# A key tile turned ahead of the query tile, and rotated right behind the maxima

**Trace summary.** How to read it: one execution, slowest core, us unless ns; L and a number is a source line. 1 busy time by engine, 2 the same in 40 slices (tenths; PEclk the granted TensorE clock), 3 DMA queues, 4 the chain that set the end, 5 groups by cost and what they waited for, 6 DMA issues and landing times.

```text
span 1485.6 us, 21505 instructions; the slowest of 8 cores (1474.8 to 1485.6 us)
## 1 busy us (share of the span) xinstructions
PE 1343.5 (90%) x8102; PEld 651.3 (44%) x8102; DVE 647.1 (44%) x1147; ACT 340.8 (23%) x596; POOL 55.0 (4%) x101
## 2 busy tenths in 40 slices
PE   0434599999999999999999999999999999999996
PEld 0212255665544445444444444444444444444442
DVE  0011466777676765842433222343112433222687
ACT  0100246655562017321000111000111000111332
POOL 2011000000000000000000000000000000000000
PEclk9967899999999999999999999999999999999998
DMA  9999998677769994499534434434434435329422
GB/s 187 206 203 204 210 167 134 121 127 131 163 139 204 228 179 84 85 164 164 98 57 78 93 57 79 91 58 85 85 58 91 79 57 96 75 57 159 126 86 85
DMA packets 23044, 180.02 MB, mean 121 GB/s; under 512 B 3168, under 2 KB 7520, under 8 KB 12448
## 3 DMA queue, kind: packets, MB, share of 16 engines
q0 software_dynamic: 15824, 155.42, 56.9%
q1 hardware_dynamic: 7120, 23.23, 4.8%
HBM read 311.26 MB, written 8.39 MB: 215 GB/s over the span
## 4 chain that ended last, share of the span: by engine, by line
PE 84%; DMA 7%; DVE 2%; issue 2%; another core or an unknown queue 2%; ACT 1%; POOL 0%; DVEq 0%; ACTq 0%; POOLq 0%
PE ps L456 40%; PE psd L456 38%; DMA regW<-w_in 3%; DMA regW<-w_ada 3%; PE ps L462 2%; DMA regW<-w_ff 1%; PE ps L619 1%; PE ps L469 1%; DVE regC L1087 1%; PE psd L598 1%; DVE regD L1087 0%; ACT regD L872 0%; PE ps L481 0%; PE ps L491 0%
## 5 line engine op out<-in xcount | busy, mean ns | idle before, releaser
L456 PE MATMUL ps<-regC,regW 128*128 128x512 bf16 (+1 forms) x1088 | 240.1, 378 | 1.7 <-DVE regC L1092 1.7
L456 PE MATMUL psd<-regC,regW 128*128 128x512 bf16 x1056 | 233.8, 379 | 1.9 <-DMA regW<-w_ff 1.4
L456 PEld LDWEIGHTS ps<-regC,regW 128*128 128x128 bf16 x1088 | 107.3, 99 | 129.2 <-issue 4.5
L456 PEld LDWEIGHTS psd<-regC,regW 128*128 128x128 bf16 x1056 | 102.9, 98 | 127.5 <-issue 4.3
L872 ACT ACTIVATE regD<-psd 128x512 f32<-128x512 f32 x65 | 38.8, 597 | 508.7 <-PE psd L456 508.7
L1087 DVE TENSOR_TENSOR regW<-regD 128x512 bf16<-128x512 f32 x64 | 44.3, 692 | 179.5 <-ACT regD L872 179.5
L456 PE MATMUL psd<-regW,regB 128*128 128x512 bf16 x496 | 117.2, 379 | 0.0
L456 PE MATMUL psd<-regW 128*128 128x512 bf16 x496 | 117.2, 379 | 0.0
L1087 DVE TENSOR_TENSOR regD<-ps,regD 128x512 f32<-128x512 f32 x82 | 56.5, 690 | 130.7 <-PE ps L456 129.2
L456 PE MATMUL ps<-regW 128*128 128x512 bf16 x464 | 109.6, 379 | 0.0
L456 PE MATMUL ps<-regW,regB 128*128 128x512 bf16 x464 | 109.6, 379 | 0.0
(11 more groups left out here) (145 smaller groups left out, 1394.3 us busy)
## 6 DMA issues: line engine op xcount, KB each, us to landing
regW<-w_ff POOLq DMA_DIRECT2D x31, 2048.0 KB, 14.6
regW<-w_ada POOLq DMA_DIRECT2D x23, 2048.0 KB, 24.5
regW<-w_in POOLq DMA_DIRECT2D x7, 2048.0 KB, 18.4
regA<-x_tm SPq DMA_DIRECT2D x8, 1024.0 KB, 24.7
regW<-w_out POOLq DMA_DIRECT2D x4, 2048.0 KB, 19.9
regC<-xT POOLq DMA_DIRECT2D x12, 640.0 KB, 37.4
y<-regA SPq DMA_DIRECT2D x7, 1024.0 KB, 3.9
regB<-xT POOLq DMA_DIRECT2D x4, 640.0 KB, 43.3
```

Of the source, the lines that this page charges most:

```text
L456: ins = te.matmul(out, lhsT=lhs, rhs=rhs, start=(first and i == 0), stop=(last and i == len(pairs) - 1))
```

**Old kernel.**

- time, median of 3 runs: 1489.73 us (1485.67 to 1490.89)
- time of the profiled execution: 1487.4 us
- span of its slowest core (core 3): 1485.6 us (all cores: 1474.8 to 1485.6)
- TensorE busy: 1343.5 us, 90% of the span
- VectorE busy: 647.1 us, 44%
- ScalarE busy: 340.8 us, 23%
- chain that ended last: TensorE 84%, DMA 7%, VectorE 2%, ScalarE 1%
- longest wait of TensorE for one releaser from 300 us to the end: 1.9 us

**Computes.**

```python
def latent_mixer(h, k_ctx, v_ctx, rope, w_in, sink, gln_g, gln_b, w_s, b_s, w_out):
    q, k, v, u, g = split_projection(h @ w_in)     # 1024 q, 256 k, 256 v, 1024 u, 1024 g columns
    q = axial_rope(q, rope)
    k = axial_rope(k, rope)
    attn = windowed_attention(q, k, v, k_ctx, v_ctx, sink)   # 8 q heads, 2 kv heads of 128
    gm = chunk_spatial_gate(u, g, gln_g, gln_b, w_s, b_s)
    return jnp.concatenate([attn, gm], axis=-1) @ w_out

def windowed_attention(q, k, v, k_ctx, v_ctx, sink):
    # block of 128 queries against 3 blocks of 128 keys and 256 context keys, one softmax
    ...

def reference(...):
    ...
    h = modulate(x, mod[:, 0], mod[:, 1])
    mix = latent_mixer(h, k_ctx, v_ctx, rope, *mixer_params)
    x = layer_norm(ALPHA * x + mod[:, 2] * mix, ln1_g[l], ln1_b[l])
    ff = squared_relu_mlp(modulate(x, mod[:, 3], mod[:, 4]), w_ff1[l], w_ff2[l])
    x = layer_norm(ALPHA * x + mod[:, 5] * ff, ln2_g[l], ln2_b[l])
```

**Patch.** On TensorE, k_flip stands ahead of q_flip in steps 4, 6 and 8, and no longer waits for ScalarE to have copied out the q tile that was turned in the same step. On VectorE, kv_take stands ahead of the q tile's rotation in steps 2, 4 and 6, right behind the maxima (and the divisors), and no longer behind that rotation. ScalarE keeps its order: q tile, then key tile.

```diff
--- before.py
+++ after.py
@@ -664,10 +664,9 @@
                         q_flip(*flipped)
                     elif k > 2:
                         te.wait_ge(*v_ot.at(k - 3))
+                        if k - 2 in KV_ROPE:
+                            k_flip(KV_ROPE[k - 2], PSB[5], 768)
                         q_flip(*flipped)
-                    if k - 2 in KV_ROPE:
-                        te.wait_ge(*s_qt.at(*flipped))
-                        k_flip(KV_ROPE[k - 2], PSB[5], 768)
                     if (c, t) in Q_ADA:
                         te.wait_ge(*v_rab.at("q", *Q_STEPS[k - 1]))
                         ada(Q_ADA[c, t], MAINS[(t + 1) % 2])
@@ -1277,11 +1276,11 @@
             for c, t in Q_STEPS:
                 k = q_step(c, t)
                 step_head(k, False)
+                if k in KV_ROPE:
+                    kv_take(KV_ROPE[k])
                 if (c, t) in Q_ADA:
                     ada_take(Q_ADA[c, t], MAINS[(t + 1) % 2])
                 q_rope(c, t, MAINS[t % 2])
-                if k in KV_ROPE:
-                    kv_take(KV_ROPE[k])
             for gi in range(16):
                 k = u_step(gi)
                 step_head(k, True)
```

**Forecast.** The prediction took TensorE to set the pace in the steps with q. Gains of 1.4 us (steps 4 and 5), 1.4 us (6 and 7) and 1.0 us (8), less 0.4 us, gave about 3.4 us: 1486.3 us, range 1482 to 1490 us.

**Outcome.** Change in run time: -0.4%.

The kernel with the change takes 1482.27 us (median of 10 runs, nine of them from 1481.66 to 1483.11) beside 1487.75 us of the kernel before (10 runs, 1485.67 to 1490.89): a ratio of 0.996, 95% interval 0.995 to 0.997, or 5.5 us less by the medians. In some runs, as in the tenth here with 1575.06 us, the cores of one half of the chip showed a lower granted clock and took longer; the medians count such runs, the ratios and their intervals leave them out. The gain is under half a per cent and clear of the noise.

A forecast was written before the change was run, and what follows sets the result against it.

The forecast's parts named there:

- the two waits: TensorE waits for ScalarE's q tile copy (steps 4, 6, 8; 3.2 us) and VectorE's output copy (steps 3, 5, 7; 1.7 us).
- That the two gains overlap: Steps 4 to 7: kv_take ends near 223.9 us, the q rotation begins where it did, the copy comes 1.4 us sooner.
- The size of the gain for a pair of steps: Some 1.4 us less for steps 4 and 5, and as much for steps 6 and 7.
- The tenths held back by ScalarE: ScalarE's copy freeing the exponentials' bank hardly comes sooner, hanging on unmoved maxima; perhaps 0.4 us off the sum.
- Step 8: Step 8 has no kv_take; some 1.0 us was to be won there.
- Nothing in steps 2 and 3: In steps 2 and 3 the change wins nothing.
- That no later stage swallows it: After the steps with q, no later wait is long enough to swallow the gain of about 3.4 us; it reaches the end.

The follow-up runs named there:

- the first comparison: The kernel with the whole change against the kernel before, 10 runs each: 1482.27 us beside 1487.75 us, ratio 0.996 (0.995 to 0.997).
- the second: The kernel with the whole change, unchanged, once more against the kernel before, on another chip: 1489.39 us beside 1494.39 us, ratio 0.9972 (0.9949 to 0.9996).

**Why the direction was right and the size too small.**

**The main cause.** The kernel became 4.5 us faster in six steps (ratio 0.996, interval 0.995 to 0.997, in the first comparison and 0.9972 in the second) because TensorE, which sets the pace there, lost two waits: that for ScalarE's copy of the q tile ahead of the key tile's transposes, about 1.05 us in each of steps 4, 6 and 8, and that for VectorE's copy of the turned output, about 0.7 us in each of steps 5 and 7, which became 0.6 us shorter. The time of the whole kernel fell by 5.5 us by the medians of the first comparison; the other 1.0 us is not explained. With TensorE's reordering alone the six steps went from 42.56 to 39.10 us (ratio 0.9966, interval 0.9954 to 0.9977); with VectorE's alone to 41.12 us (0.9983, interval 0.9974 to 0.9993); with both to 38.08 us.

The steps are six of those in which a q tile is projected (steps 3 to 8), each measured from the start of its scores to the start of the next step's, on a core without a stall there.

**Which waits, and that they are on the path: right.** The prediction took TensorE for the engine that sets the pace, and named the two waits, 3.2 us and 1.7 us in total. Both are gone on all eight cores, and the chain from 207 to 256 us, in which VectorE's rotations had 17.6%, now names VectorE in none of its larger shares.

**That the two gains overlap, since kv_take fits in VectorE's idle time only in part: right in kind, and smaller than forecast.** The prediction had the projection of step 4 end 1.1 us sooner, so that kv_take, VectorE's rotation of the key tile, would run past its end and the q rotation would begin where it did. It is so: kv_take began at 214.74 us, where the projection ended, and the q rotation at 216.21 us, 4.46 us after the scores opened, against 224.02 - 219.50 = 4.52 us before. The copy of the turned output then came 218.21 - 211.75 = 6.46 us after the scores of step 4 opened, where it had been 227.62 - 219.50 = 8.12 us. But what the overlap costs is little. The two waits of a pair of steps, 1.05 and 0.7 us, are 1.75 us, of which the prediction kept 1.4 us; 1.66 us was won. In all six steps TensorE's reordering alone saved 3.46 us, VectorE's alone 1.44 us and both 4.5 us, so 0.4 us was lost between them.

**The size of the gain for a pair of steps: too small.** The prediction put 1.4 us on steps 4 and 5, the 226.21 to 227.62 us of kv_take, and as much on 6 and 7. Measured from scores to scores, the pairs gained 7.00 + 6.68 - 5.94 - 6.08 = 1.66 us and 7.00 + 7.67 - 5.97 - 7.04 = 1.66 us. From the start of the q rotation to the copy behind it VectorE took 227.62 - 224.02 = 3.60 us before and takes 218.21 - 216.21 = 2.00 us now: taking kv_take out of this stretch saved 1.60 us and not 1.41, since the way from the start of the rotation's last operation to the next piece of work is also shorter, 217.60 to 218.21 us where it was 225.41 to 226.21. This is the first term that was mis-sized, 0.26 us in each pair: the prediction put kv_take's own 1.41 us where the whole stretch behind the rotation counts.

**The tenths held back by ScalarE: not there.** The prediction took 0.4 us off, because ScalarE's copy that frees the bank of the exponentials (224.99 us, 5.49 us after the scores of step 4 opened) hangs on maxima that do not move. It came 216.49 - 211.75 = 4.74 us after them, 0.75 us sooner. ScalarE's rows of step 4, on core 3 before and then on core 0 after:

```profile
222.36 0.79 ACT L872 ACTIVATE regD<-psd,regD 128x640 bf16<-128x640 f32 x1
...
224.47 0.63 ACT L872 ACTIVATE regD<-ps,regD 128x128 bf16<-128x128 f32 x2 [0.46 <-PE ps L619]
224.99 0.70 ACT L872 ACTIVATE regD<-ps 128x640 bf16<-128x640 bf16 x1
```

```profile
214.43 0.79 ACT L871 ACTIVATE regD<-psd,regD 128x640 bf16<-128x640 f32 x1 [0.44 <-DVE regD L1094]
...
215.99 0.62 ACT L871 ACTIVATE regD<-ps,regD 128x128 bf16<-128x128 f32 x2
216.49 0.72 ACT L871 ACTIVATE regD<-ps 128x640 bf16<-128x640 bf16 x1
```

Its exponentials, which do hang on the maxima, began 222.36 - 219.50 = 2.86 us after the scores and now begin 214.43 - 211.75 = 2.68 us after them. Most of the rest came from the two copies of the scaled output that stand between: before, they waited 0.46 us for TensorE's product with V, and now they do not wait, as that product comes sooner. So the copy hung on TensorE and not on the maxima, and the wait of 0.46 us in the trace of the kernel before already said so. Step 8, which only lost the wait for ScalarE, gained its full 7.00 - 5.97 = 1.03 us. This is the second term.

**Nothing in steps 2 and 3: nearly right.** With kv_take moved in step 2 alone, step 3 went from 7.21 to 7.07 us and the time of the whole kernel did not change measurably (0.9993, interval 0.9983 to 1.0003).

**The sum.** It was 1.4 + 1.4 + 1.0 - 0.4 = 3.4 us, which gave 1486.3 us from 1489.7 us. The steps show 1.66 + 1.66 + 1.03 + 0.13 = 4.5 us. So the step that failed is the size of these terms: 1.4 us for a pair of steps where 1.66 us was won, 0.4 us taken off where nothing was held back, and nothing for step 3, which gained 0.13 us. The forecast time missed by 4.0 us. Of these, 1.1 us are the terms. Another 2.0 us come from where the prediction started, the median of three runs of the kernel before, 1489.7 us; with ten runs it is 1487.75 us. The last 1.0 us is the difference between the medians, 5.5 us, and the steps. Nothing in the steps explains it, and it is not seen with the whole change alone: TensorE's reordering alone took 4.9 us off the median where its steps show 3.5 us, and VectorE's alone 2.9 us where they show 1.4 us (both were set against the same runs of the kernel before, so the two do not confirm each other). A repeat with the whole change, on another chip than these two, gave 0.9972, or 4.2 us, with an interval from 0.6 to 7.6 us, and the kernel before set against itself 1.0001 (0.9983 to 1.0019). Chance in the stage ahead of the steps is the likeliest cause, since step 0 of one kernel opened at 186.2 us on one core in one run and at 200.6 us in another; it is not shown. That the time of 1482.27 us lies inside the stated 1482 to 1490 us, at its very edge, is luck in part.

**That no later stage swallows it: right.** From the last scores to the end the eight cores took 1097.5 to 1101.3 us before and 1097.9 to 1101.2 us after.

**Why the order matters.** The wait was there because the key tile and the q tile are turned in one bank of PSUM, one written by TensorE while ScalarE would read the other. The Trainium skill, in PSUM — Partial Sum Buffer, the section "PSUM bank collisions raise a hardware error", says that such a pair must be kept apart by bank and quadrant and not by address. No run here shows a collision. What the traces show is the price of the order kept by a wait, 1.05 us with TensorE idle, and the same order kept for nothing when both writes stand together ahead of the copies. With the two transposes behind the q tile's and no wait, TensorE could write while ScalarE reads; that was not tried, so how much of the 1.05 us the new order wins by itself and how much the missing wait is not told apart.

**What to carry to other kernels.**

Where two results of one engine share a bank and another engine copies them out, write both and then let both be copied; a write, a copy and a write again puts the copy and two wake-ups (here 1.05 us of idle time for 0.60 us of copying) on the writer's path. A piece of work that is off the path, and stands on its engine ahead of the copy that the busiest engine waits for, belongs into an idle stretch of its engine, even if it does not fit there whole. It wins about the smaller of the two, that wait or the idle stretch, within 0.2 us here. With 1.66 us of idle time and a wait of 0.7 us the move shortened step 5 by 0.66 us and step 7 by 0.88 us; with the idle time down to 0.45 us, as TensorE's reordering left it, by 0.45 us and 0.46 us; and in step 3, with no idle time ahead of the rotation and a wait of 0.26 us, by 0.14 us. And price such a change by steps, from one step's mark to the next on a core without a stall, since single times of one kernel here differ by more than the gain (1485.67 to 1490.89 us).

**What the runs showed of the hardware.**

The stage ahead of the steps, in which weights stream in, differs by 11 us between the cores of one execution (step 0's scores opened at 184.8 us on core 1 and at 195.6 us on core 3 of the kernel before), and by 14 us between two executions of the kernel after (186.2 and 200.6 us on core 7; the two may be on different chips), while a step without a stall repeats within 0.15 us in most cases. And TensorE has single stalls for which the profile shows no cause, 1.5 and 1.2 us long on core 3 after, nearly all of them in steps 4 and 7 and on some cores only; they are in the kernel before as well, where step 4 of core 2 took 10.5 us and not 7.0 us. The two that stand in step 4, of core 3 after (1.47 us) and of core 2 before (1.62 us), are ahead of the same instruction, the next to last matmul of the scores. What they are is open.
